# A recurrence's filler matmuls, split in two around the inverse's product

**Trace summary.** The page is one execution under the profiler, slowest core; times in us unless marked ns, Lnnn a source line. Parts: engine busy times, 40 slices in busy tenths (PEclk is TensorE's granted clock), DMA queues, the critical chain, the costliest instruction groups (busy, mean ns, idle before and its releaser), DMA issues.

```text
span 1733.4 us, 31305 instructions
## 1 busy us (share of the span) xinstructions
PE 1665.1 (96%) x14082; PEld 1193.4 (69%) x14082; DVE 578.1 (33%) x1011; ACT 446.6 (26%) x766; POOL 0.2 (0%) x4
## 2 busy tenths in 40 slices
PE   7999999999999998999999999999999999999997
PEld 6577878977999876678788765555555555555553
DVE  1644235626555327143375131212121212121212
ACT  2401333436334321023244321111111111112112
POOL 0000000000000000000000000000000000000000
PEclk9999999999999999799999989999999999999999
DMA  8312424433554331132244449999999999999991
GB/s 342 110 39 80 171 78 146 177 134 138 190 183 182 146 122 62 73 135 87 108 146 167 197 183 417 416 389 348 418 416 399 354 414 417 406 344 411 416 417 69
DMA packets 60950, 409.29 MB, mean 236 GB/s; under 512 B 4368, under 2 KB 4752, under 8 KB 27920
## 3 DMA queue, kind: packets, MB, share of 16 engines
q1 hardware_dynamic: 60528, 405.94, 59.7%
q10 hardware_dynamic: 288, 1.31, 0.2%
HBM read 406.19 MB, written 1.05 MB: 235 GB/s over the span
## 4 chain that ended last, share of the span: by engine, by line
PE 86%; DMA 5%; DVE 4%; ACT 3%; issue 1%; SPq 0%; ACTq 0%; DVEq 0%
PE ps L606 84%; PE ps L627 3%; DMA pairs_last<-stream 2%; DMA ring<-stream 2%; DVE arena L1765 1%; DVE arena L1762 1%; ACT arena L1437 1%; DVE x L1765 0%; DVE arena L1807 0%; ACT arena L1499 0%; DMA par<-params 0%; ACT arena L1525 0%; DVE arena L2092 0%; DVE arena L1947 0%; ACT hT L1447 0%
## 5 line engine op out<-in xcount | busy, mean ns | idle before, releaser
L1765 DVE TENSOR_TENSOR arena<-arena,ps 128x512 f32<-128x512 f32 (+3 forms) x190 | 110.8, 583 | 677.2 <-ACT arena L1723 523.7
L606 PE MATMUL ps<-ring,arena 128*32 128x128 f32 (+3 forms) x3504 | 327.0, 370 | 6.6 <-DMA ring<-stream 4.5
L606 PE MATMUL ps<-hT,ring 128*128 128x256 f32 x1216 | 282.1, 389 | 2.9 <-ACT arena L1499 2.7
L606 PEld LDWEIGHTS ps<-hT,ring 128*128 128x128 f32 x1216 | 232.4, 194 | 42.7 <-ACT arena L1499 7.8
L606 PEld LDWEIGHTS ps<-ring,arena 128*32 128x32 f32 (+1 forms) x3504 | 171.4, 124 | 128.7 <-issue 71.0
L606 PE MATMUL ps<-h_parts,gate_up_w 128*128 128x256 f32 x1440 | 176.6, 281 | 1.7 <-DVE h_parts L1765 0.9
L606 PEld LDWEIGHTS ps<-h_parts,gate_up_w 128*128 128x128 f32 x1440 | 173.6, 188 | 5.5 <-DVE h_parts L1765 2.1
L606 PE MATMUL ps<-arena 64*64 64x64 f32 (+10 forms) x2160 | 159.3, 261 | 10.6 <-DVE arena L2092 4.1
L606 PE MATMUL ps<-pairs_first,arena 128*64 128x256 f32 (+3 forms) x1744 | 157.4, 369 | 1.0 <-DMA pairs_first<-stream 1.0
L606 PE MATMUL ps<-pairs_last,arena 128*64 128x256 f32 (+3 forms) x1600 | 151.7, 374 | 4.5 <-DMA pairs_last<-stream 3.7
L1723 ACT ACTIVATE arena<-ps 128x512 f32<-128x512 f32 x88 | 52.5, 597 | 390.4 <-PE ps L606 390.4
(11 more groups left out here) (253 smaller groups left out, 1236.0 us busy)
## 6 DMA issues: line engine op xcount, KB each, us to landing
ring<-stream SPq DMA_DIRECT2D x78, 1536.0 KB, 6.4
ring<-stream SPq DMA_DIRECT2D x44, 2048.0 KB, 14.7
pairs_last<-stream SPq DMA_DIRECT2D x22, 2048.0 KB, 15.5
pairs_first<-stream SPq DMA_DIRECT2D x22, 2048.0 KB, 15.3
ring<-stream SPq DMA_DIRECT2D x44, 1024.0 KB, 11.1
pairs_last<-stream SPq DMA_DIRECT2D x22, 1024.0 KB, 10.9
pairs_first<-stream SPq DMA_DIRECT2D x22, 1024.0 KB, 10.8
con<-consts SPq DMA_DIRECT2D x1, 2175.0 KB, 22.4
```

Of the source, the lines that this page charges most:

```text
L606: return pe.matmul(o, a, b, start=start, stop=stop, skip_group_check=True)
L1765: return dve.tensor_tensor(o, a, b, op)
```

**Starting point.**

- time, median of 3 runs: 1737.91 us (1724.54 to 1745.36)
- profiled execution, its own time: 1735.18 us
- span of the profile: 1733.4 us
- TensorE matmul busy: 1665.1 us (96%)
- TensorE weight load busy: 1193.4 us (69%)
- VectorE busy: 578.1 us (33%)
- ScalarE busy: 446.6 us (26%)
- mean granted TensorE clock: 0.985
- chain that ended last: PE 86%, DMA 5%, DVE 4%, ACT 3%

**Task.**

```python
h = rms_norm(x, norm_mix[l])
p_nsa, p_pool, p_rwkv, p_gla = _split(h @ w_in[l], (NSA_IN, POOL_IN, RWKV_IN, GLA_IN))
...
def step(state, inp):
    r_t, w_t, k_t, v_t, kk_t, b_t = inp
    s_kk = jnp.einsum('bhvk,bhk->bhv', state, kk_t)
    state = (state * w_t[:, :, None, :] - s_kk[..., None] * b_t[:, :, None, :]
             + v_t[..., None] * k_t[:, :, None, :])
    return state, jnp.einsum('bhvk,bhk->bhv', state, r_t)
_, y = lax.scan(step, jnp.zeros((B, H, hd, hd), f32), xs)
```

**Change tried.** Each chunk's fill is issued in two halves. The first half now stands between the product for z and the wait for VectorE's copy of z; the second stays where the whole fill was. For blocks 6, 7 and 9 a half is four of the eight products over the contraction; for block 8, which has two blocks of 256 columns, it is one of them. The wait for bank 4 is ahead of the first half, and the signal to ScalarE behind the second. All other callers of `fill` issue it whole.

```diff
-            def fm_chunk(l, ch, o):
+            def fm_chunk(l, ch, o, kcs=range(KC)):
...
-                for kc in range(KC):
+                for kc in kcs:
...
-            def fill(l, k):
+            def fill(l, k, half=None):
 
                 if k == 0:
                     pe.wait_ge(proj_act, 4 * l + 4)
-                else:
+                elif half != 1:
                     pe.wait_ge(fill_copied, 10 * l + k)
+                kcs = range(KC) if half is None else range(KC // 2 * half, KC // 2 * (half + 1))
                 if k < 8:
...
-                    for kc in range(KC):
+                    for kc in kcs:
...
                 elif k == 8:
-                    fm_chunk(l, 9, bank(4)[:, 0:256])
-                    m = fm_chunk(l, 10, bank(4)[:, 256:512])
+                    if half != 1:
+                        m = fm_chunk(l, 9, bank(4)[:, 0:256])
+                    if half != 0:
+                        m = fm_chunk(l, 10, bank(4)[:, 256:512])
                 else:
-                    m = fm_chunk(l, 11, bank(4)[:, 0:256])
-                m.then_inc(fill_done, 1)
+                    m = fm_chunk(l, 11, bank(4)[:, 0:256], kcs)
+                if half != 0:
+                    m.then_inc(fill_done, 1)
...
                     m.then_inc(seq_pe, 1)
+                    fill(l, 6 + ch, 0)
                     pe.wait_ge(seq_dve, 12 * l + 3 * ch + 1)
                     for h in range(4):
                         m = mm(bank(1)[rows, h * HD:(h + 1) * HD], rw_xt[rows, inv_slot(par2, 4 * tt + h), :],
                                rw_z[rows, h * HD:(h + 1) * HD])
                     m.then_inc(seq_pe, 1)
-                    fill(l, 6 + ch)
+                    fill(l, 6 + ch, 1)
                     pe.wait_ge(seq_dve, 12 * l + 3 * ch + 2)
```

**Effect.** The edit saved 1.0% of the run time.

The changed kernel took 1723.45 us (median of 8 runs, 1719.54 to 1732.43) against 1741.73 us (median of 8 runs) for the kernel before: ratio 0.9897, 95% interval 0.9858 to 0.9935. The profiled execution took 1729.21 us, with a span of 1727.4 us and a mean granted clock of 0.988 (0.985 before). The forecast was 1734 us, range 1724 to 1744.

A forecast was written before the change was run, and what follows sets the result against it. The prediction took TensorE to bound the chunk loops, with its wait for VectorE's copy of z on the path. Closing eight waits of 0.51 us gave 1737.9 - 4.1 = 1733.8 us, predicted as 1734 us, range 1724 to 1744 us.

The forecast's parts named there:

- the wait for VectorE's copy of z lies on the path, and half a fill closes it: Chunk loop, both layers: TensorE waits 4.1 us in all for this copy; half a fill, about 2.7 or 1.8 us, covers it.
- 8 x 0.51 = 4.1 us for the closed wait: Eight chunks of the recurrence, four per layer: each loses its 0.51 us TensorE wait, 4.1 us less in all.
- should simply begin earlier: Work after the loops in both layers, chained to TensorE, moves ahead: 1737.9 - 4.1 = 1733.8 us.
- once its gaps are closed: Layer 0's loop might then run at layer 1's lower clock, adding 12 us: 1746 us; strongest way to the other side.
- where the loops lie: Chunk loops: granted clock taken as 1.00 in layer 0's loop and 0.77 in layer 1's.
- the 13.9 us in layer 1: Layer 1's loop: time taken as first to second copy of z, against 10.8 us in layer 0.
- price of about 3 us for a chunk at the lower clock: Layer 0's loop: each of four chunks would lose about 3 us at the lower clock, 12 us in all.
- the range: Whole kernel: 1724 to 1744 us around 1734 us, with chance 0.92 for within 1%.

**Why the prediction was right in its direction and too small in its size.**

**The main cause of the measured gain is TensorE's granted clock.** The first comparison gave 1723.45 us against 1741.73 us. Repeated on one chip, the changed kernel took 1720.8 us in the mean of 12 runs and the kernel before 1732.6 us in the mean of 21; the larger difference of the first comparison is in part luck, as its eight runs of the kernel before, with their median of 1741.7 us, lay high in the spread of that kernel. In the same runs the mean granted clock was 0.992 against 0.986, and the clock loss, (1 - mean granted clock) x span, was 14.0 us and 24.1 us. Over 51 runs of the kernel before, one us of clock loss went with 0.88 us of time, so about 8.9 of the 11.8 us are clock, and 2.9 us, with a standard error of 0.5 us, are the order of the work.

**Right: the wait for VectorE's copy of z lies on the path, and half a fill closes it.** TensorE waited 0.51 us in each of eight chunks for VectorE's copy of z, 4.1 us in all; in the changed trace nothing waits for it or for the copy of u, and the halves of the fill (2.85 us for 384 columns, 1.99 us for the smallest) cover both copies.

**Slightly off: the sum's one term, 8 x 0.51 = 4.1 us for the closed wait.** At full clock a chunk shrank from 10.78 to 10.39 us, by 0.39 us, 3.1 us in all. The split has a price: with the same split and the gap left open a chunk took 10.97 us, 0.19 us more than before. Closing the gap took 0.58 us from that.

**Wrong: that what follows "should simply begin earlier".** This is the step that failed. The sum put the clock at nothing, though the rows in hand showed layer 1's loop at 0.77, and the clock's part was 8.9 us. The clock stood in the prediction only as the way to a slower time, "once its gaps are closed". It went the other way: closing the gaps raised it. Four variants show by their means that the place of this gap decides, and not the split. With one unused product of 0.70 us put in the gap, which shortens no chunk, the clock loss was 16.4 us against 22.8 us and the kernel took 1727.9 us against 1732.4 us (a difference with a standard error of 2.2 us). With the wait put back between the narrow products and the half fill, all else as in the changed kernel, the loss was 22.2 us and the time 1733.6 us. With the whole fill ahead of the wait, so that a gap of the same 0.51 us opened behind the inverse's product instead, the loss was 14.1 us. And with the gap made longer (5.8 us in all instead of 4.1) it was 21.9 us. So the loss was 22 to 24 us where the gap stands in both layers directly behind the 4.4 us of narrow products that end a chunk, and 14 to 17 us where it does not (the first comparison's eight runs of the change with their 16.6 us among them).

**The gap is not all of it.** Both profiles of the changed kernel have a fall in layer 0's loop at 145.5 us, at the end of a run of narrow products and with no wait of TensorE since 109 us. With the unused product of 256 columns behind each such stretch, and with the whole fill there, the profiles have no fall in either loop. Why narrow products without a gap can draw the clock down as well is open.

**Read wrongly: where the loops lie.** The prediction took layer 0's loop to run at full clock, from a stretch that ends at 144 us; the loop runs to 155 us, and its clock had fallen at 144.7 us (0.57 from 144 to 152 us). And the 13.9 us in layer 1 lie between the second and the third copy of z, not the first and the second: its first copy is at 697.47 us, 13.93 us ahead of the second. Its price of about 3 us for a chunk at the lower clock holds all the same.

The Trainium skill, page "TensorE: Matmul & The Clock Gate", section "Part 1: The HAM clock gate (the "warmup" mystery)", says of the gate that "the default state is throttled, and activity releases the throttle". By that rule a filled gap should help the clock and not hurt it; the runs agree in the sign (16.4 us of loss with useless work in the gap, 22.8 us without). Its section "HAM oscillation — how this bites in real kernels" tells of long waits for transfers ahead of each fall; here the gaps were of 0.5 us, behind narrow products, and the fall at 145.5 us had none.

**Too narrow: the range.** It ran from 1724 to 1744 us around a kernel before whose times spread over 21 us, and took that spread as chance. The spread is itself in the clock: over 51 runs the kernel before ranged from 1722 to 1749 us as its clock ranged from 0.993 to 0.976, while the changed one, over the 20 runs of both comparisons, stayed between 1716.8 and 1732.4 us at 0.994 to 0.986. The change took away the upper part of the spread.

What stays open: how the gain divides between the layers (with the change in layer 1 alone the mean was 3.7 us below that of the kernel before, 0.3 of the gain, with a standard error of 2.4 us), how much of the loss saved lies in the loops themselves, why the falls come in some executions and not in others, and why a gap behind the inverse's product does no harm, beyond what lies ahead of it.

**What to carry to other kernels.**

Where a profile shows the granted clock below full in a stretch in which TensorE is over 90% busy, look for short idle gaps directly behind runs of narrow products, and price a change that fills them with a term for the clock as well; here that term was about 9 us, beside 3 us for the shorter chunks. If no useful work can be moved there, an unused product is a cheap test. When single runs of a kernel differ by 1%, set their times against their mean granted clocks before judging a change by one profile: here the two profiles differed by 6 us and the means by 12.

**What the runs showed of the hardware that was not expected.**

- With gaps of 0.51 us behind 4.4 us of narrow products the clock loss over the program was 22.8 us, with gaps of the same length behind a wide fill and 0.68 us of narrow products 14.1 us. A gap of 0.7 us in the first place did no more than one of 0.5 us (21.9 us). In the profiles a fall in a loop lasted about 3.5 or 7 us, at the half level:
```profile
725.00:727.00 2.00, 1.49 (x11) 1.19 (x11) 0.55 (x2) 0.00 (x0) 0.00 (x0) 0.50 0.00 0
```
- The clock also fell where TensorE did not wait. In layer 0 of the changed kernel it fell at 145.5 us, at the end of 4.4 us of narrow products and after 36 us without a wait (the row from 145 to 149 us above is that fall):
```profile
137.77 3.72 PE L606 MATMUL ps<-hT,ring 128*128 128x256 f32 x16
...
141.33 4.42 PE L606 MATMUL ps<-arena 128*128 128x128 f32 x48
...
145.68 3.60 PE L606 MATMUL ps<-hT,ring 128*128 128x256 f32 x8
```
- At half clock the records of a fill of 384 columns (two for each product of the program) followed each other by 0.64 us instead of 0.34 us. In layer 1 of the changed kernel the clock fell at about 698.5 us, 0.15 us after the first half fill had begun (698.37), and 2.2 us after a wait of 0.53 us ahead of the product for z, which the change leaves as it is:
```profile
696.32 2.12 PE L606 MATMUL ps<-arena 128*64 128x64 f32 x16 [0.53 <-DVE arena L1770]
```
```profile
698.00:702.00 4.00, 4.00 (x10) 2.31 (x10) 0.42 (x1) 0.00 (x0) 0.00 (x0) 0.57 0.22 49
```
- Splitting a fill of eight products around eight short ones cost 0.19 us a chunk with no wait added; moving the whole fill ahead of them, with the wait moved too, cost the same.
